# Expert rows and results by indirect transfers, and gate and up products in steps of 1,024 columns

**Profile.** One profiled execution on the slowest core, in us unless ns is written; L12 is line 12 of the kernel. 1 busy time (PEld: TensorE's weight loads), 2 busy tenths in 40 slices (PEclk: granted clock), 3 DMA queues, 4 the chain that ended last, 5 costly groups with the idle time before them and its releaser, 6 DMA issues.

```text
span 1754.4 us, 25120 instructions
## 1 busy us (share of the span) xinstructions
PE 1676.5 (96%) x9521; PEld 1426.9 (81%) x9521; DVE 1331.9 (76%) x1461; ACT 1066.1 (61%) x1062; POOL 190.8 (11%) x234
## 2 busy tenths in 40 slices
PE   8979999999899978999999999999999999999996
PEld 7845999999889956888888888888888888888885
DVE  6883554555776747588898888888888988988985
ACT  5542543435662344677777777776776777776773
POOL 5021211004264601100000000000000000000000
PEclk9958999999999987999999999999999999999998
DMA  9542454553430026499899899899899999999992
GB/s 302 179 146 62 148 190 144 213 176 124 144 105 1 1 73 217 151 367 377 305 369 375 306 364 387 299 365 377 308 363 349 335 361 338 343 367 332 338 380 78
DMA packets 199194, 445.47 MB, mean 254 GB/s; under 512 B 9569, under 2 KB 20995, under 8 KB 199071
## 3 DMA queue, kind: packets, MB, share of 16 engines
q1 hardware_dynamic: 184698, 423.88, 67.0%
q0 software_dynamic: 3968, 12.85, 2.5%
q10 hardware_dynamic: 10448, 7.65, 1.4%
HBM read 437.28 MB, written 7.29 MB: 253 GB/s over the span
## 4 chain that ended last, share of the span: by engine, by line
PE 84%; DVE 8%; ACT 3%; issue 2%; POOL 1%; PEld 1%; DMA 0%; PEldq 0%; ACTq 0%; DVEq 0%; POOLq 0%
PE bank L2693 17%; PE bank L2672 12%; PE bank L2677 12%; PE bank L2673 12%; PE bank L967 5%; PE bank L971 5%; PE bank L980 5%; PE bank L2643 2%; ACT weight_hi L555 2%; DVE weight_lo L558 1%; PE bank L2465 1%; PE bank L2653 1%; PE bank L2475 1%; PE bank L2478 1%; PE bank L2287 1%
## 5 line engine op out<-in xcount | busy, mean ns | idle before, releaser
L558 DVE TENSOR_TENSOR weight_lo<-weight_ring,weight_hi 128x2048 fp32r<-128x2048 f32 (+1 forms) x352 | 797.9, 2274 | 234.4 <-ACT weight_hi L555 218.4
L555 ACT ACTIVATE weight_hi<-weight_ring 128x2048 fp32r<-128x2048 f32 (+1 forms) x358 | 680.2, 1903 | 305.6 <-PE bank L980 95.9
L2672 PE MATMUL bank<-weight_hi,h_lo 128*128 128x512 f32 x896 | 354.3, 395 | 0.1
L2673 PE MATMUL bank<-weight_hi,h_hi 128*128 128x512 f32 x896 | 349.6, 390 | 0.0
L2677 PE MATMUL bank<-weight_lo,h_hi 128*128 128x512 f32 x896 | 240.5, 390 | 0.0
L2677 PEld LDWEIGHTS bank<-weight_lo,h_hi 128*128 128x128 f32 x896 | 168.2, 188 | 36.0
L2672 PEld LDWEIGHTS bank<-weight_hi,h_lo 128*128 128x128 f32 x896 | 168.3, 188 | 34.4 <-DVE h_lo L2023 0.4
L2673 PEld LDWEIGHTS bank<-weight_hi,h_hi 128*128 128x128 f32 x896 | 168.4, 188 | 33.7
L2693 PE MATMUL bank<-weight_hi,h_lo 128*128 128x512 f32 x448 | 121.3, 393 | 1.8 <-DVE h_lo L2028 1.8
L2693 PE MATMUL bank<-weight_hi,h_hi 128*128 128x512 f32 x448 | 120.7, 391 | 0.0
L2693 PE MATMUL bank<-weight_lo,h_hi 128*128 128x512 f32 x448 | 120.0, 390 | 0.0
(11 more groups left out here) (521 smaller groups left out, 2158.6 us busy)
## 6 DMA issues: line engine op xcount, KB each, us to landing
weight_ring<-in_moe_wg SPq DMA_DIRECT2D x104, 1024.0 KB, 7.1
weight_ring<-in_moe_wu SPq DMA_DIRECT2D x96, 1024.0 KB, 7.3
weight_ring<-in_moe_wd SPq DMA_DIRECT2D x88, 1024.0 KB, 6.5
work<-in_moe_wd SPq DMA_DIRECT2D x24, 1024.0 KB, 7.0
weight_ring<-in_w_in_o SPq DMA_DIRECT2D x8, 2048.0 KB, 8.7
work<-in_moe_wu SPq DMA_DIRECT2D x16, 1024.0 KB, 6.0
weight_ring<-in_ffn_wg SPq DMA_DIRECT2D x5, 2048.0 KB, 7.8
weight_ring<-in_ffn_wu SPq DMA_DIRECT2D x5, 2048.0 KB, 9.0
```

What stands on the lines that cost most here:

```text
L555: return SC.activation(whi[:, p % SPLIT, 0:size], src, ACT.Copy).then_inc(sig("hi_done"), 1)
L558: V.tensor_tensor(wlo[:, p % SPLIT, 0:size], src, whi[:, p % SPLIT, 0:size].bitcast(F32), ALU.subtract)\
L2672: PE.matmul(out, hte_l[:, j, :], hi[:, jj, :], start=j == 0, stop=False)
L2673: PE.matmul(out, hte_h[:, j, :], hi[:, jj, :], start=False, stop=False)
```

**Starting point.**

| what | before |
|---|---|
| median of three runs | 1749.12 us (1747.65 to 1750.9) |
| span of the profiled execution; its own time is one of the three runs, which are listed without saying which | 1754.4 us |
| TensorE products busy | 1676.5 us, 96% |
| TensorE weight load busy (overlaps the products) | 1426.9 us, 81% |
| VectorE busy | 1331.9 us, 76% |
| ScalarE busy | 1066.1 us, 61% |
| GpSimd busy | 190.8 us, 11% |
| chain that ended last | PE 84%, DVE 8%, ACT 3%, issue 2% |
| moved by DMA | 445.47 MB, mean 254 GB/s; 199194 packets |
| issue to landing, 1 MB of gate, up and down weights | 7.1, 7.3 and 6.5 us |
| granted TensorE clock, mean of the span | 0.966 of full speed |

**Task.**

```python
D_MODEL = 1024
N_EXPERTS = 8
TOP_K = 2
D_FF_E = 3584

def swiglu(h, wg, wu, wd):
    return (jax.nn.silu(h @ wg) * (h @ wu)) @ wd

def moe_swiglu(h, router_w, wg, wu, wd):
    logits = (h @ router_w).astype(jnp.float32)
    top_v, top_i = lax.top_k(logits, TOP_K)
    gates = jax.nn.softmax(top_v, axis=-1)
    comb = jnp.sum(jax.nn.one_hot(top_i, N_EXPERTS, dtype=jnp.float32) * gates[..., None], axis=-2)
    out = jnp.zeros_like(h)
    for e in range(N_EXPERTS):
        out = out + comb[..., e:e + 1].astype(h.dtype) * swiglu(h, wg[e], wu[e], wd[e])
    return out
```

**Modification.** Rows of all experts but the first are put in the order of their slots in a buffer in HBM, by six indirect transfers from the token rows; each expert's 128 rows are then loaded with one transfer and transposed (`gathered`), and no product selects them. Results of all experts but the last are stored in HBM as they are, and in the last expert six indirect transfers fetch each token's two results, which VectorE scales and adds in one place (`add_taken`). Both buffers are filled with zeros earlier in the kernel. The first expert's rows and the last expert's results still go by one-hot products, as do the further passes. Gate and up products go in steps of 1,024 columns (three of them and one of 512), in four pieces of two row blocks each, so that one descriptor of such a piece is 4 KB and not 2 KB; activations have one buffer of 1,024 columns where they had two of 512. The diff, cut to its core:

```diff
-        NSTEP = FE // CHUNK_COLS
+        STEP_COLS = 2 * CHUNK_COLS
+        NSTEP = -(-FE // STEP_COLS)
         KF = CHUNK_COLS // P
+        def step_halves(c):
+            return (min(FE, (c + 1) * STEP_COLS) - c * STEP_COLS) // CHUNK_COLS
...
-        m_act = cut(NTT * D, 2, CHUNK_COLS)
-        m_sil = cut(NTT * D + 2 * CHUNK_COLS, 2, CHUNK_COLS)
+        m_act = cut(NTT * D, STEP_COLS)
+        m_sil = cut(NTT * D + STEP_COLS, STEP_COLS)
...
@@ -674,11 +703,13 @@
                         sp.wait_ge(*at("out_o_psum", KD))
                         sp.wait_ge(*at("states1_written", 16 * (HC - NLENT)))
                     if kind == "d":
-                        r0 = c * CHUNK_COLS + part * (CHUNK_COLS // 2)
+                        r0 = c * STEP_COLS + part * (CHUNK_COLS // 2)
                         src = A["moe_wd"][0, e, r0:r0 + CHUNK_COLS // 2, :]
                     else:
-                        src = A["moe_w" + kind][0, e, part * (D // 2):(part + 1) * (D // 2), c * CHUNK_COLS:(c + 1) * CHUNK_COLS]
-                    sp.dma_start(piece_view(raw_piece(n), kind), src.rearrange("(j p) n -> p j n", p=P))\
+                        w = step_halves(c) * CHUNK_COLS
+                        r = P * PIECE // w
+                        src = A["moe_w" + kind][0, e, part * r:(part + 1) * r, c * STEP_COLS:c * STEP_COLS + w]
+                    sp.dma_start(piece_view(raw_piece(n), kind, c), src.rearrange("(j p) n -> p j n", p=P))\
                       .then_inc(sig(f"raw{n % RAW}_loaded"), 16)
             load_expert(0, 0, True)
...
                 gp.wait_ge(*at("ffn_sil", m + 1))
                 GP.tensor_tensor(sil[:, m % 4, :], sil[:, m % 4, :], rms[1], ALU.mult).then_inc(sig("ffn_scaled"), 1)
+            GP.memset(zero_rows, 0.0).then_inc(sig("zeros_made"), 1)
+            gp.wait_ge(*at("zeros_made", 1))
+            for dst in [rows_of[n] for n in range(NE)] + [y_of[NE - 1]]:
+                gp.dma_start(dst, zero_rows).then_inc(sig("zeros_written"), 16)
...
                 GP.tensor_tensor(inv[:, 0, :], inv[:, 0, :], inv[:, m, :], ALU.add).then_inc(sig("norm3_sum"), 1)
...
+            for k in range(2):
+                for i, (t0, n) in enumerate(TOK):
+                    gp.indirect_dma_start(rows_of.rearrange("e c d -> (e c) d"), bass.IndirectOffsetOnAxis(slot_i[0:n, k, i:i + 1], 0),
+                                          h_tok[0:n, i, :], None, bounds_check=NE * CAP - 1, oob_is_err=False)\
+                      .then_inc(sig("rows_sent"), 16)
+            gp.wait_ge(*at("rows_sent", 16 * 2 * NTT))
+            def load_rows(e):
+                gp.wait_ge(*at("moe_disp", e * 2))
+                gp.dma_start(slot_rows, rows_of[e]).then_inc(sig("rows_loaded"), 16)
+            def store_y(e):
+                gp.wait_ge(*at("y_out", (e + 2) * YC))
+                gp.dma_start(y_of[e], y_rows).then_inc(sig("y_stored"), 16)
+            load_rows(1)
+            store_y(0)
+            with gp.Fori(1, NE - 1) as e:
+                load_rows(e + 1)
+                store_y(e)
+            gp.wait_ge(*at("y_stored", 16 * (NE - 1)))
+            for k in range(2):
+                for i, (t0, n) in enumerate(TOK):
+                    gp.indirect_dma_start(y_taken[k][i][0:n, :], None, y_of.rearrange("e c d -> (e c) d"),
+                                          bass.IndirectOffsetOnAxis(take_i[0:n, k, i:i + 1], 0)).then_inc(sig("y_taken"), 16)
...
@@ -1368,13 +1434,18 @@
             def tr_out(it, c):
                 act_e.wait_ge(*at("moe_tr", it * NSTEP + c + 1))
-                SC.activation(act_h[:, c % 2], bank[4][:, :].rearrange("p (k t) -> p k t", k=KF), ACT.Copy).then_inc(sig("tr_hi"), 1)
-            def act_expert(it, more):
+                for hf in range(step_halves(c)):
...
+                        if n_c is None and not first:
+                            act_e.wait_ge(*at("y_stored", it * 16))
                         for hf in range(YC):
-                            SC.activation(y_hi[:, hf * CHUNK_COLS:(hf + 1) * CHUNK_COLS], bank[5 + hf][:, :], ACT.Copy)\
-                              .then_inc(sig("y_high"), 1)
+                            cols = slice(hf * CHUNK_COLS, (hf + 1) * CHUNK_COLS)
+                            if n_c is None:
+                                SC.activation(y_rows[:, cols], bank[5 + hf][:, :], ACT.Copy).then_inc(sig("y_out"), 1)
+                            else:
+                                SC.activation(y_hi[:, cols], bank[5 + hf][:, :], ACT.Copy).then_inc(sig("y_high"), 1)
...
+                for hf in range(step_halves(c)):
+                    part = slice(hf * KF, (hf + 1) * KF)
+                    last = V.tensor_tensor(act_l[:, part], bank[(4, 7)[hf]][:, :].rearrange("p (k t) -> p k t", k=KF),
+                                           act_h[:, part].bitcast(F32), ALU.subtract)
+                last.then_inc(sig("tr_out"), 1)
+            def slot_numbers():
...
+                link(V.tensor_scalar(take_f, slot_f, float((NE - 1) * CAP), None, ALU.min))
+                V.tensor_copy(slot_i, slot_f)
+                V.tensor_copy(take_i, take_f).then_inc(sig("slots"), 1)
+            def add_taken():
+                dve.wait_ge(*at("y_taken", 16 * 2 * NTT))
+                for k in range(2):
+                    for i, (t0, n) in enumerate(TOK):
+                        last = V.scalar_tensor_tensor(acc[0:n, i, :], y_taken[k][i][0:n, :], gates[0:n, i, k:k + 1], acc[0:n, i, :],
+                                                      ALU.mult, ALU.add)
+                    link(last)
+            def dve_expert(it, more, first=False, last_one=False, n_c=None):
                 for n, (kind, c, part) in enumerate(order_e):
-                    if kind == "g" and part and c:
+                    if kind == "g" and final_part(c, part) and c:
                         tr_lo(it, c - 1)
-                    if kind == "u" and part:
+                    if kind == "u" and final_part(c, part):
                         dve.wait_ge(*at("sil", it * NSTEP + c + 1))
                         wait_used(dve, it, "u", c)
-                        V.tensor_tensor(m_act[:, c % 2, :], m_sil[:, c % 2, :], bank[c % 2 * 2 + 1][:, :], ALU.mult).then_inc(sig("act_done"), 1)
-                        if c == 2 and more:
-                            dve.wait_ge(*at("moe_w", it + 1))
-                            select(e_next)
+                        for hf in range(step_halves(c)):
+                            cols = slice(hf * CHUNK_COLS, (hf + 1) * CHUNK_COLS)
+                            last = V.tensor_tensor(m_act[:, cols], m_sil[:, cols], bank[2 + hf][:, :], ALU.mult)
...
+                        if c == 0 and first:
+                            slot_numbers()
+                        if c == 1 and first:
+                            dve.wait_ge(*at("moe_disp", 2))
+                            select(NE - 1)
+                        if c == 2 and last_one:
+                            add_taken()
...
-                    if n == PER - 1:
+                    if n == PER - 1 and n_c is not None:
...
-                    if n in (1, 3) and owed:
-                        add_up(it - 1, e_done, n // 2)
...
-            def transposes(it, c):
-                pe.wait_ge(*at("act_done", it * NSTEP + c + 3))
+            def gathered(it):
+                pe.wait_ge(*at("rows_loaded", it * 16))
+                for j in range(KD):
+                    r, jj = divmod(j, KD // 2)
+                    last = PE.transpose(bank[(7, 3)[r]][:, jj * CAP:(jj + 1) * CAP], slot_rows[:, j * P:(j + 1) * P], ident[:])
+                    if jj == KD // 2 - 1:
+                        last.then_inc(sig("moe_disp"), 1)
+            def transposes(it, c, n_c):
+                pe.wait_ge(*at("act_done", it * NSTEP + c + 2))
...
+                for k in range(step_halves(c) * KF):
+                    last = PE.transpose(bank[(4, 7)[k // KF]][:, k % KF * P:(k % KF + 1) * P], m_act[:, k * P:(k + 1) * P], ident[:])
...
-            def product(it, kind, c, out):
-                for part in range(2):
+            def product(it, kind, c):
+                nh = step_halves(c)
+                outs = [(bank[(0 if kind == "g" else 2) + hf][:, :], slice(hf * CHUNK_COLS, (hf + 1) * CHUNK_COLS)) for hf in range(nh)]
+                per = KD // (2 * nh)
+                for part in range(2 * nh):
                     hi, lo = split_piece(it, kind, c, part)
-                    for jj in range(KD // 2):
-                        j = part * (KD // 2) + jj
-                        PE.matmul(out, hte_l[:, j, :], hi[:, jj, :], start=j == 0, stop=False)
-                        PE.matmul(out, hte_h[:, j, :], hi[:, jj, :], start=False, stop=False)
+                    for jj in range(per):
+                        j = part * per + jj
+                        for out, cols in outs:
+                            PE.matmul(out, hte_l[:, j, :], hi[:, jj, cols], start=j == 0, stop=False)
```

(156 more changed lines are left out.)

60 lines of the change are left out of this document (31 added, 29 removed).

**Forecast.** TensorE was taken as the bound: 55 us saved at seven boundaries gave a floor near 1694 us; waits, additions, slot numbers and zero fills made it 1710, and some 3 us for descriptors 1713 us, range 1698 to 1732.

**Outcome.** Change in run time: -2.3%.

| what | before | after |
|---|---|---|
| median of four runs | 1748.66 us (1747.65 to 1750.9) | 1710.9 us (1708.75 to 1714.47) |
| ratio of the times | | 0.9771 (95% interval 0.9749 to 0.9794) |
| span of the profiled execution | 1754.4 us (longer than any of its four runs) | 1708.5 us (its own time 1710.05 us) |
| one expert's period, boundary to boundary | 126.54 us | 119.54 us |
| first dispatch to the end of the span | 1030.7 us | 986.7 us |

The change makes the kernel 2.3% faster. A period is the time from one boundary between experts to the next, read from the starts of the same group on TensorE. Before, the dispatch at 1222.87 us in the earlier trace rows is followed by

What follows compares the result with a forecast made beforehand.

Steps and rivals of the forecast that it cites:

- The bound: Expert stage: TensorE sets the time, busy for 109.85 us of a 110 us stretch at the full clock.
- the main term: Seven boundaries between experts: work taken off TensorE saves 7.8 us each, 55 us together.
- dispatch for transposes: Boundary between experts: a dispatch of 5.52 us gives way to eight transposes of about 0.9 us, 4.6 us saved.
- the combine products: Boundary between experts: twelve products, started every 0.23 us, leave TensorE, 2.8 us saved.
- the small transposes: Boundary between experts: three small transposes leave TensorE, about 0.4 us saved.
- The wait behind the shorter boundary: Before each expert's last down product: TensorE waits 1.2 us for evictions, at eight experts 10 us lost.
- The burst of additions: Last expert: six additions of gathered results together on VectorE, some 8 us, half of which reaches TensorE.
- The descriptors: Expert weights: 378 GB/s asked, 370 moved mostly with 2 KB descriptors; 4 KB should lift that, partial lift losing some 3 us.
- The way to a slower kernel: Expert stage: row traffic mixed with weights holds 346 GB/s, period 130 us, kernel near 1775 us; slower given 0.05.
- slot numbers and zero fills: Making slot numbers and filling buffers with zeros costs about 2 us.

**Why the prediction was right.**

1713 us was forecast, with 1698 to 1732 us as the range; 1710.9 us was measured.

**The bound and the main term were right.** The forecast said that TensorE is the bound between the experts' boundaries too, and that each of seven boundaries gives back about 7.8 us: a dispatch of 5.5 us replaced by transposes of 0.9 us, and 2.8 us of combine products and 0.4 us of small transposes taken out. In the traces the period fell from 126.54 to 119.54 us, 7.0 us net, and 8.0 us before the new wait of 0.98 us is counted. The terms agree less closely than their sum: dispatch for transposes gave 4.24 us and not 4.6, the combine products 2.72 us, the small transposes 0.28 us, and some 0.7 us were in no term. The work taken off TensorE at the boundaries is the main cause of the result, and the runs show it: with the dispatch put back the period was 122.80 us and the kernel took 1736.05 us; with twelve products of the combine's shape as well it was 125.52 us and 1751.26 us, against 1752.13 us for the kernel before in the same session. The dispatch is dear for its size: its operands are plain float32, and 24 products of 128 columns take 5.3 us, 0.22 us each, about as long as the 0.227 us of a rounded product of 512 columns. The Trainium skill's page "FP8 and Floating Point Precision", section "TensorE Precision Notes", says that true FP32 makes four passes through the array; the two durations agree with that.

**The wait behind the shorter boundary was right.** The forecast gave 1.2 us at each of eight experts, 10 us, since the dispatch had also covered the evictions before the last down product. Measured were 8.7 us in eight waits, 0.98 us at a boundary. The kernel before already had one of them, 1.8 us in the last expert, so 6.9 us are new.

**The burst of additions was sized too small.** The six additions of the fetched results stand together on VectorE in the last expert. They were taken as some 8 us there, half of which would reach TensorE. VectorE was busy with it for 7.4 us; TensorE stood for 5.23 us and then ran at half the clock, which cost 2.3 us more: 7.5 us for the 4 us forecast. The forecast had no term for the clock after a stall.

**The descriptors were read wrongly.** The forecast took 370 GB/s at a full DMA share as what 2 KB descriptors can move, expected 378 GB/s to be asked for, and let the 4 KB descriptors lift that rate, with some 3 us lost in between. The step that failed is the reading of a full share as a ceiling. With 2 KB descriptors back, and all else as changed but the order of products within a step, the kernel took 1707.3 us with an unchanged period of 119.53 us and moved 376 GB/s, in 63659 packets over 400 us where 42353 had done. The descriptor size was worth nothing here, so that half of the change has no part in the gain. The Trainium skill's page "DMA: Bandwidth & Descriptors", section "Specifications", gives 512 B as the smallest transfer for line rate; the equal times at 2 and 4 KB agree with it.

**The way to a slower kernel did not happen.** It was that row traffic mixed with the weights would hold the rate at 346 GB/s. The rate was 380 GB/s: 346 had been what TensorE asked for, not what the DMA engines could give.

**That the forecast came within 2 us is partly luck.** The expert stretch became 44.0 us shorter, 5 us more than the 39 us that the forecast had before it took off 3 us for the descriptors, while the medians differ by only 37.8 us. The 6 us between lie, by the traces, ahead of the experts, where the spread between executions is as large: against the 1752.13 us of nineteen later runs of the kernel before, the difference is 41.2 us and 3 us are left. The forecast had 2 us for slot numbers and zero fills. The slot numbers are made in the first expert, which became 0.1 us longer; whether the zero fills cost anything was not tried and stays open.

**What to carry to other kernels.**

Ask what each piece of work on the bounding engine also hides: a boundary that is shortened uncovers the evictions behind it, here 1 us of every 8 gained. A full DMA share was no sign of a limit here: at a share of 1.02 the engine that reads the weights never waited for a transfer. Look at its waits, and at the rate in a stretch that asks for more, before a descriptor size is changed for it. Work that is moved off the bounding engine into one burst on a feeder engine was paid for as a stall of 5.2 us and then as 2.3 us at the lower clock; whether the same additions, spread over the expert, would have cost less was not tried.

**What was not expected of the hardware.**

The periods repeat to within 0.03 us, but whole executions of one kernel spread by about 10 us, and in the two traces that can be compared the difference sits ahead of the experts. Start of the first dispatch in TensorE's timeline and clock of the core (from the view by cores), for the kernel with dispatch and twelve products put back, with 4 KB descriptors

```profile
727.03 0.68 PE L2752 MATMUL bank<-work 128*128 128x128 f32 x4 [0.17 <-DVE work L2095]
...
core 0: 1754.5 us, clock 0.964
```

and with 2 KB descriptors, where everything ahead of the experts but the first weight transfers is the same

```profile
717.96 0.80 PE L2752 MATMUL bank<-work 128*128 128x128 f32 x5 [0.16 <-DVE work L2095]
...
core 0: 1745.6 us, clock 0.971
```

The spans differ by 8.9 us, the first dispatch by 9.1 us, and from there on both take 1027.5 to 1027.6 us. The longer one has the lower mean granted clock. The descriptors are not the reason: the ten runs of each kernel reach as far, from 1746.72 to 1756.09 us and from 1746.65 to 1757.06 us. The nineteen runs of the kernel before reach from 1748.97 to 1759.88 us; where in the kernel these differ is not shown. Why executions differ there stays open. A difference of a few us between two kernels is therefore read from periods in the trace, not from medians of four runs.
